# Query products of a latent attention on column halves and quarters of TensorE, rotated four heads at a time

**Profiler page.** One profiled execution on the slowest core, in us unless ns is written; L12 is line 12 of the kernel. 1 busy time (PEld: TensorE's weight loads), 2 busy tenths in 40 slices (PEclk: granted clock), 3 DMA queues, 4 the chain that ended last, 5 costly groups with the idle time before them and its releaser, 6 DMA issues. The chain is left out here.

```text
span 2329.1 us, 28490 instructions
## 1 busy us (share of the span) xinstructions
PE 2127.1 (91%) x11572; PEld 1220.6 (52%) x11572; DVE 708.6 (30%) x1558; ACT 523.0 (22%) x1219; POOL 300.2 (13%) x306
## 2 busy tenths in 40 slices
PE   7999999999999999969999898959996999989991
PEld 3446643434545687445555454457754555545550
DVE  1055325343665455452111010151125211101104
ACT  2123221122553145112212112130001212121111
POOL 0000000221332311101111111031000111111101
PEclk9999998999999999979999999979997999999996
DMA  9315242222002222159999999962134999999993
GB/s 345 131 56 185 93 171 91 87 94 72 1 24 90 91 76 76 25 214 395 426 423 423 425 423 416 402 256 90 37 117 176 364 424 424 422 423 424 422 404 137
DMA packets 100664, 545.97 MB, mean 234 GB/s; under 512 B 13376, under 2 KB 27497, under 8 KB 66586
## 3 DMA queue, kind: packets, MB, share of 16 engines
q1 hardware_dynamic: 80950, 504.17, 53.7%
q0 software_dynamic: 19232, 39.56, 4.8%
q10 hardware_dynamic: 340, 0.28, 0.0%
HBM read 538.86 MB, written 28.94 MB: 244 GB/s over the span
## 5 line engine op out<-in xcount | busy, mean ns | idle before, releaser
L751 PE MATMUL ps<-arena,ring 128*128 128x512 f32 (+10 forms) x1968 | 589.9, 460 | 10.6 <-DVE arena L2181 2.2
L751 PEld LDWEIGHTS ps<-arena,ring 128*128 128x128 f32 (+2 forms) x1968 | 354.7, 191 | 233.9 <-issue 192.9
L1210 PE MATMUL ps<-ring,arena 128*64 128x256 f32 x3296 | 375.2, 384 | 6.1 <-ACT arena L1634 3.2
L1210 PEld LDWEIGHTS ps<-ring,arena 128*64 128x64 f32 x3296 | 233.9, 138 | 127.6 <-issue 4.6
L832 PE MATMUL ps<-ring,arena 128*128 128x512 f32 (+1 forms) x560 | 248.1, 600 | 4.9 <-ACT arena L1600 2.6
L1223 PE MATMUL ps<-ring,arena 128*64 128x512 f32 x880 | 206.0, 611 | 26.6 <-DMA ring<-in_moe_w_down_dram 26.6
L2287 DVE SCALAR_TENSOR_TENSOR arena<-arena,ps 128x256 f32<-128x256 f32 x78 | 32.8, 421 | 565.2 <-ACT arena L1644 565.2
L1210 PE MATMUL ps<-arena 128*64 128x256 f32 x1696 | 192.6, 381 | 0.0
L2564 POOL DMA_INDIRECT assignment_rows<-arena x78 | 81.6, 1046 | 797.1 <-ACT arena L1650 754.3
L832 PEld LDWEIGHTS ps<-ring,arena 128*128 128x128 f32 (+1 forms) x560 | 102.3, 186 | 137.7 <-issue 136.7
L1210 PEld LDWEIGHTS ps<-arena 128*64 128x64 f32 x1696 | 119.4, 137 | 60.5
(11 more groups left out here) (312 smaller groups left out, 1825.3 us busy)
## 6 DMA issues: line engine op xcount, KB each, us to landing
ring<-in_moe_w_down_dram SPq DMA_DIRECT2D x45, 2048.0 KB, 27.9
ring<-in_moe_w_up_dram SPq DMA_DIRECT2D x44, 2048.0 KB, 30.8
ring<-in_moe_w_gate_dram SPq DMA_DIRECT2D x43, 2048.0 KB, 25.9
arena<-in_moe_w_gate_dram SPq DMA_DIRECT2D x21, 2048.0 KB
arena<-in_moe_w_up_dram SPq DMA_DIRECT2D x20, 2048.0 KB
arena<-in_moe_w_down_dram SPq DMA_DIRECT2D x19, 2048.0 KB
ring<-in_ada_w_dram SPq DMA_DIRECT2D x12, 2048.0 KB, 8.7
ring<-in_a_w_in_dram SPq DMA_DIRECT2D x12, 1536.0 KB, 11.6
```

The costliest lines, as they stand in the source:

```text
L751: ins = pe.matmul(dst, w, m, start=i == 0, stop=i == len(pairs) - 1)
L1210: ins = pe.matmul(ps[CAP * i:CAP * (i + 1), bank_, 256 * j:256 * (j + 1)], rows_t[:, k, :], w[:, k, 256 * i:256 * (i + 1)], start=k == 0, ...
```

**Starting point.**

- median of 3 runs: 2330.11 us (2327.92 to 2335.69)
- the profiled execution's own time: 2330.78 us
- span of the profile: 2329.1 us
- TensorE busy: 2127.1 us, 91%
- VectorE busy: 708.6 us, 30%
- ScalarE busy: 523.0 us, 22%
- GpSimd busy: 300.2 us, 13%
- first and last start of a score product of the second attention: 563.1 and 724.8 us

**Computes.**

```python
N_HEADS_B, QK_NOPE_DIM, QK_ROPE_DIM, V_HEAD_DIM = 16, 64, 32, 64
Q_LORA_RANK, KV_LORA_RANK = 256, 128
# cq: (512, 256) and ckv: (512, 128), both after an RMS norm; kr: (512, 32), rotated
q  = (cq @ b_w_uq).reshape(512, 16, 64 + 32)        # per head: q_nope, q_rope
kv = (ckv @ b_w_ukv).reshape(512, 16, 64 + 64)      # per head: k_nope, v
q_rope = q_rope * cos + half_swapped(q_rope) * sin  # by position
s = (q_nope @ k_nope.T + q_rope @ kr.T) * 96 ** -0.5
y = softmax(s) @ v                                  # then gated, and b_w_out
```

**Patch.** The query product of a head is split in two. `qn` now makes the 64 plain features of two heads, each on one half of TensorE's columns, and `qr` makes the 32 rotated features of four heads, each on one quarter. The four rotated parts lie under each other on 128 partitions (`q_rope`), are shuffled by one VectorE instruction and rotated by three GpSimd instructions, and ScalarE then copies each head's 32 rows into its query tile (`rope_out`). In the loop, `qr` (for every second pair) and the keys come in a pair's unit 1, the queries in unit 3, and the copies of the rotated rows in units 5 and 6.

```diff
--- before.py
+++ after.py
@@ -228,11 +228,10 @@
     j += [f"fac_{c}" for c in range(9)]
     j += [f"outA_{t}" for t in range(NT)]
     j += [f"lat_{c}" for c in range(4)] + ["rms0", "rms1"] + ["gateb1", "sgB_0", "sgB_1"] + [f"vB_{t}" for t in range(NT)]
-    for h in range(4):
-        j += [f"qn_{h}"] + [f"kn_{h}"] * (h % 2 == 0)
+    j += ["qr_0", "kn_0", "qn_0", "kn_2", "qn_2"]
     j += [f"sgB_{c}" for c in range(2, DC)]
-    for h in range(4, HB):
-        j += [f"qn_{h}"] + [f"kn_{h}"] * (h % 2 == 0)
+    for h in range(4, HB, 2):
+        j += [f"qr_{h}"] * (h % 4 == 0) + [f"kn_{h}", f"qn_{h}"]
     j += [f"outB_{t}" for t in range(NT)]
     for c in range(DC):
         j += [f"uy_{c}", f"ux_{c}"] + ([f"ra_{c - 1}", f"ri_{c - 1}"] if c else [])
@@ -274,9 +273,9 @@
     return 2 * (u // 8) + u % 2, u % 8 // 2
 
 
-def head_ahead(u, at):
-
-    return 2 * (u // 8 + 1) + at.index(u % 8) if u >= 8 and u // 8 < HB // 2 - 1 and u % 8 in at else None
+def pair_ahead(u, at):
+
+    return 2 * (u // 8 + 1) if u >= 8 and u // 8 < HB // 2 - 1 and u % 8 == at else None
 
 
 def build(nc, a, out):
@@ -356,6 +355,7 @@
         qB = [at(R0 + 4096 + 512 * i, S) for i in range(4)]
         kB = [at(R0 + 8192 + 512 * i, S) for i in range(4)]
         q_swap = at(R0 + 10240, S)
+        q_rope = at(R0 + 12288, S)
         krB = at(R0 + 6144, S)
         latB = at(R0 + 6656, 3 * S).rearrange("p (c t) -> p c t", t=S)
         rot = at(R0 + 11264, 2 * S).rearrange("p (c t) -> p c t", t=S)
@@ -468,7 +468,7 @@
         lnp_in, row_cols_in = sem("lnp_in"), sem("row_cols_in")
         half_out = sem("half_out")
         lat_sq, lat_ready, rms_sd = (sem(n) for n in ("lat_sq", "lat_ready", "rms_sd"))
-        q_swapped, qr_ready, kr_ready = (sem(n) for n in ("q_swapped", "qr_ready", "kr_ready"))
+        q_swapped, rotated, qr_ready, kr_ready = (sem(n) for n in ("q_swapped", "rotated", "qr_ready", "kr_ready"))
         bd_in = [sem(f"bd_in{i}") for i in range(2)]
         xc_ready, gelu_sq, gelu_in, gelu_th = (sem(n) for n in ("xc_ready", "gelu_sq", "gelu_in", "gelu_th"))
         route_ready = sem("route_ready")
@@ -597,7 +597,7 @@
                 "win_a": lambda: f"qkv{s[1]}_{(2, 5, 9)[s[0]]}" if s[0] < 3 else f"sgA_{3 * s[1] + 2}",
                 "wout_a": lambda: "outA_3",
                 "win_b": lambda: ("lat_3", "sgB_3", "sgB_7")[s],
-                "ukv": lambda: "kn_14", "uq": lambda: "qn_15",
+                "ukv": lambda: "kn_14", "uq": lambda: "qn_14",
                 "wout_b": lambda: "outB_3",
                 "lru_in": lambda: f"{'ux' if s > 1 else 'uy'}_{3 + 4 * (s % 2)}",
                 "lru_out": lambda: "outC_3",
@@ -1074,17 +1074,29 @@
                 for h, b in enumerate((b0, b1)):
                     ins = pe.matmul(b, latB[:, 2, P * t:P * (t + 1)], wv[:, 8 * h:8 * h + 8, 1, :], start=True, stop=True)
                 end(ins)
-            def qn_kn(h):
-                b0, _ = begin(f"qn_{h}")
-                end(product(b0[0:QW, :], [(wq[:, k, QW * h:QW * (h + 1)], latB[:, k, :]) for k in range(2)]))
-                if h % 2 == 0:
-                    b0, _ = begin(f"kn_{h}")
-                    for i in range(2):
-                        ins = pe.matmul(b0[64 * i:64 * i + 64, :], wv[:, h + i, 0, :], latB[:, 2, :], start=True, stop=True)
-                    end(ins)
-
-            for h in range(4):
-                qn_kn(h)
+            def q_parts(name, h, heads, lo, hi):
+                b0, _ = begin(name)
+                n = hi - lo
+                for k in range(2):
+                    for i in range(heads):
+                        w = wq[:, k, QW * (h + i) + lo:QW * (h + i) + hi]
+                        ins = pe.matmul(b0[n * i:n * i + n, :], w, latB[:, k, :], start=k == 0, stop=k == 1)
+                end(ins)
+
+            def keys(h):
+                if h % 4 == 0:
+                    q_parts(f"qr_{h}", h, 4, NOPE, QW)
+                b0, _ = begin(f"kn_{h}")
+                for i in range(2):
+                    ins = pe.matmul(b0[64 * i:64 * i + 64, :], wv[:, h + i, 0, :], latB[:, 2, :], start=True, stop=True)
+                end(ins)
+
+            def queries(h):
+                q_parts(f"qn_{h}", h, 2, 0, NOPE)
+
+            for h in (0, 2):
+                keys(h)
+                queries(h)
             for c in range(2, DC):
                 sg_b_job(c)
 
@@ -1098,6 +1110,7 @@
                         taken(pe, "vB_3")
                     pe.wait_ge(qr_ready, h + 1)
                     taken(pe, f"kn_{h - h % 2}")
+                    taken(pe, f"qn_{h - h % 2}")
                 pe.wait_ge(scores_read, U - 1)
                 b = ps[:, 4 + U % 2, :]
                 pe.matmul(b, qB[h % 4][0:QW, P * t:P * (t + 1)], kB[h % 4][0:QW, :], start=True, stop=True)\
@@ -1124,8 +1137,10 @@
             for u in range(NUB + 4):
                 if u < NUB:
                     scores_b(u)
-                if head_ahead(u, (1, 3)):
-                    qn_kn(head_ahead(u, (1, 3)))
+                if pair_ahead(u, 1):
+                    keys(pair_ahead(u, 1))
+                if pair_ahead(u, 3):
+                    queries(pair_ahead(u, 3))
                 if 2 <= u < NUB + 2:
                     turn_probs(NUA + u - 2, scores_sb, 512)
                 if u >= 4:
@@ -1560,23 +1575,33 @@
             for t in range(NT):
                 done(act, f"vB_{t}")
                 free(act.activation(halves(vB[:, t, :]), job_pair(f"vB_{t}"), ACT.Copy), f"vB_{t}")
-            def qn_kn_out(h):
-                name = f"qn_{h}"
+            def pair_out(name, to, h):
                 done(act, name)
                 if h >= 4:
                     act.wait_ge(scores_ready, NUA + 8 * (h // 2 - 1))
-                free(act.activation(qB[h % 4][0:QW, :], job_bank(name)[0:QW, :], ACT.Copy), name)
-                if h % 2 == 0:
-                    name = f"kn_{h}"
-                    done(act, name)
-                    mark(act.activation(kB[h % 4][0:NOPE, :], job_bank(name)[0:NOPE, :], ACT.Copy))
-                    settle()
-                    free(act.activation(kB[h % 4 + 1][0:NOPE, :], job_bank(name)[NOPE:P, :], ACT.Copy), name)
-
-            for h in range(4):
-                qn_kn_out(h)
+                mark(act.activation(to[h % 4][0:NOPE, :], job_bank(name)[0:NOPE, :], ACT.Copy))
+                settle()
+                free(act.activation(to[h % 4 + 1][0:NOPE, :], job_bank(name)[NOPE:P, :], ACT.Copy), name)
+
+            def keys_out(h):
+                if h % 4 == 0:
+                    done(act, f"qr_{h}")
+                    act.wait_ge(qr_ready, h)
+                    free(act.activation(q_rope, job_bank(f"qr_{h}"), ACT.Copy), f"qr_{h}")
+                pair_out(f"kn_{h}", kB, h)
+
+            def rope_out(h):
+                act.wait_ge(rotated, h // 4 + 1)
+                r = ROPE * (h % 4)
+                act.activation(qB[h % 4][NOPE:QW, :], q_rope[r:r + ROPE, :], ACT.Copy).then_inc(qr_ready, 1)
+
+            for h in (0, 2):
+                keys_out(h)
+                pair_out(f"qn_{h}", qB, h)
             for c in range(2, DC):
                 silu_tanh(f"sgB_{c}", sgB[:, c, :])
+                if c >= 4:
+                    rope_out(c - 4)
             for u in range(NUB + 2):
                 if u < NUB:
                     U = NUA + u
@@ -1584,8 +1609,13 @@
                     act.wait_ge(pt_ready, U - 2)
                     act.activation(scores_sb[U % 3], ps[:, 4 + U % 2, :], ACT.Exp, bias=nmax[:, 4 + U % 4:5 + U % 4],
                                    scale=SCALE_B, accum_out=dsum[:, U % 4:U % 4 + 1]).then_inc(scores_read, 1)
-                if head_ahead(u, (1, 3)):
-                    qn_kn_out(head_ahead(u, (1, 3)))
+                if pair_ahead(u, 1):
+                    keys_out(pair_ahead(u, 1))
+                if pair_ahead(u, 3):
+                    pair_out(f"qn_{pair_ahead(u, 3)}", qB, pair_ahead(u, 3))
+                for i in range(2):
+                    if pair_ahead(u, 5 + i):
+                        rope_out(pair_ahead(u, 5 + i) + i)
                 if u >= 2:
                     pt_copy(NUA + u - 2, pt_b)
             turn_copy(2, 4)
@@ -2113,10 +2143,10 @@
 
             def swap_q(h):
 
-                taken(vec, f"qn_{h}")
+                taken(vec, f"qr_{h}")
                 if h:
-                    vec.wait_ge(qr_ready, h)
-                vec.stream_shuffle(q_swap[NOPE:QW, :], qB[h % 4][NOPE:QW, :], SWAP).then_inc(q_swapped, 1)
+                    vec.wait_ge(rotated, h // 4)
+                vec.stream_shuffle(q_swap, q_rope, SWAP).then_inc(q_swapped, 1)
 
             def scores_max_b(U):
                 vec.wait_ge(scores_ready, U + 1)
@@ -2134,8 +2164,7 @@
                 vec.scalar_tensor_tensor(oT_b[:, pair - 9, :], ps[:, (7, 3)[pair % 2], :], 0.5, sgB[:, pair - 9, :],
                                          ALU.mult, ALU.mult).then_inc(o_copied, 1)
 
```

(20 more changed lines are left out.)

**Effect.** The edit hardly moved the run time (-0.13%).

The changed kernel took 2329.78 us (median of 20 runs, 2326.48 to 2331.45) against 2331.93 us for the kernel before (20 runs): a ratio of 0.9987, 95% interval 0.9981 to 0.9993. So it is faster by 0.13%, some 3 us (1.6 to 4.4; the two medians alone differ by 2.2), which is within 0.3%.

The account below looks back on a forecast made before the run. TensorE was taken to set the pace in the second attention's score loop, with query products paid in full. Terms 6 + 2 - 2.5 gave 5.5 us less: 2324.5 us, range 2318 to 2334.

Parts of the forecast that it names:

- the query products: Second attention's score loop, TensorE: query products on column parts save 6 us, 4.8 in the loop and 1.2 ahead.
- fewer GpSimd operations: Score loop: rotations fall from 36 to 9 operations, so VectorE's normalisations slow less and TensorE waits less; 2 us saved.
- new copies on ScalarE: Score loop: 32-row copy per head, near 0.59 us, before transposes PV awaits; six stalls of about 0.4, 2.5 us lost.
- the price of what was removed: TensorE: sixteen query products of four instructions go, 1.88 us each in the loop; 7.5 us per four heads.
- The price of what was added: TensorE, per four heads: 5.9 us, from about 1.9 per pair's unrotated queries and about 2.1 for the rotated product.
- The way to slower: TensorE: quarters overlap only in twos, 3.8 us each, 7 us gain lost; copies stall heads 0.6; 2339 us; slower 0.10.

**Why the prediction was right on the time, and where its sum was off.**

The forecast was 5.5 us less than 2330.1: 6 from the query products, 2 from fewer GpSimd operations, minus 2.5 for new copies on ScalarE. The time of 2329.78 us lay in its range of 2318 to 2334, 5.3 above the 2324.5 it named, and within 0.3% was the outcome to which it gave the largest chance. The kernel became 0.13% faster (interval 0.07% to 0.19%), about 3 us, so the gain was overstated. The direction and the kind of each term held; the sizes didn't: the query products brought 1.8 us less than forecast and the copies cost 1.2 more, while GpSimd brought 2.0 more. That this made up for two thirds of the other two errors was luck.

**The main cause of the small gain: a new wait took the place of the one removed.** Before, one unit of each pair lasted 2.75 us instead of 2.08, because GpSimd's operations slowed a VectorE normalisation to about 1.47 us; six pairs, 4.0 us. With GpSimd's operations cut to 8 of 512 positions in the kernel before, every such unit fell to 2.08 and the loop by 4.0 us. After the change that unit is 2.08, but the unit before it rose to 2.69: six times 0.61, 3.7 us. ScalarE's new 0.63 us copy of rotated rows stands between an exponential and the copy of transposes that the next PV product needs. Moved behind that copy, in the changed kernel, it cost nothing: the loop fell by 3.6 us and the kernel took 0.9966 of the time before, against 0.9987 for the change as it was.

**The new copies, forecast at 2.5 us: mechanism right, size 3.7.** The forecast said a copy near 0.59 us, in one of two places without slack, six stalls of about 0.4 us. The place and the six held: the other copy of a pair stands ahead of a PV product that needs no newer transposes. Only the size was off; nearly the whole copy showed, 0.61 us.

**GpSimd, forecast at 2 us: too small, and not simply due to fewer operations.** The stall that went was worth 4.0 us. But with the rotation done head by head again in the changed kernel, which puts 36 operations into the loop in place of 9, the loop stayed at 157.7 us (it takes 158.85 in the changed kernel's profile, 1.1 of them from a fall of the clock), although six normalisations again took 1.25 to 1.34 us. Three of them fell into the unit that waited for ScalarE anyway, the other three into a unit with the keys' product. With the wait for ScalarE removed as well, the same 36 operations cost 1.8 us. So rotating four heads at once is worth nothing in the kernel as changed, and 1.8 us in one with the ScalarE order mended. The other 2.2 of the 4.0 us then come, by difference, from where the rotations fall: a group of four heads in every second pair, instead of two heads in each.

The Trainium skill, "GPSIMD Engine Reference", section Specifications, says that GpSimd's SBUF interfaces are shared with VectorE, with contention when VectorE's instruction runs in a 2-port mode or has two SBUF inputs. The traces agree that there is contention for this tensor_scalar: 0.49 us alone, up to 1.48 beside GpSimd's work.

**The query products, forecast at 4.8 us in the loop and 1.2 ahead: 2.9 and 1.3.** The step that failed is the price of what was removed. The forecast divided busy time by count: 1.88 us for one head's product, 7.5 for four heads. The 1.88 includes an end that the next product overlaps; the unit with such a product is only 3.80 - 2.08 = 1.72 us longer, 6.9 for four heads. The price of what was added came out at the 5.9 us per four heads of the forecast, by two errors that cancel: a pair's product on halves costs 4.10 - 2.08 = 2.02 where 1.9 was forecast, and the rotated parts of four heads 5.10 - 3.24 = 1.86 where 2.1 was. A pair's jobs went from 4.6 to 4.1 us, 0.48 saved where 0.8 was forecast. Ahead of the loop, from the first of these products to the first score it took 563.12 - 512.69 = 50.4 us before and 564.13 - 514.99 = 49.1 after.

Why does a pair's product on halves cost 2.02 us when one head's at full width cost 1.72, though the halves run side by side? Because of entering and leaving the column parts. With the same queries as one full-width product the unit fell by 0.30 us, to what one head's product had cost, with all copies in place. The same eight instructions on halves took 1.71 us before another product on halves and 1.87 before one at full width, where no weight load ran ahead; and a score product before them gave way 0.09 us later. The Trainium skill, "TensorEngine Tiling (Array Packing)", section Key Properties, says that a change of tiling mode drains TensorE; the trace agrees, with 0.16 us on leaving the halves and 0.09 on entering.

**The way to slower, quarters that overlap only in twos, didn't come.** Forty-eight instructions on quarters took 5.8 us together, at 598 ns each.

**The sum with the measured terms:** 2.9 + 1.3 + 4.0 - 3.7 = 4.5 us, at the edge of the measured 1.6 to 4.4. In the profiled execution of the changed kernel a stretch of 2.5 us at half clock took back another 1.1 us. Over its 20 runs, the four with a mean granted clock of 0.957 or 0.958 took 2326.5 to 2327.5 us and the sixteen at 0.954 to 0.956 took 2327.7 to 2331.5, so part of the spread goes with the clock. Why the clock falls in some runs stays open, and so does the rest of the difference. Profiled executions also differ where the change does nothing: the first query product started at 512.69 to 514.99 us in the seven profiles, at 512.69 and 514.24 in the two that make it head by head, and at 513.08 to 514.99 in the others.

**What to carry to other kernels.**

Price a product in a pipelined loop by the distance between the starts of its neighbours with and without it, not by its busy time over its count. Going to column parts and back isn't free: it cost 0.30 us a time here, so where the work can be laid out at full width instead, that was the cheaper form. On an engine that works in program order, put new work behind the instruction that another engine awaits, even when the engine has time to spare: ScalarE was busy for 101.8 of 155 us of this loop. Two waits in one unit hide each other: removing or adding one shows nothing until the other is gone.

**What the runs showed of the hardware that was not expected.**

Four products on column quarters ran fully side by side: sixteen instructions of 512 positions added 1.86 us to a unit, where four instructions at full width added 1.72. GpSimd's elementwise operations took 1.26 to 1.45 us over 32 partitions and over 128 alike. The granted clock fell to 0.50, which is 1.2 GHz, for 2.5 us in one profile, soon after a TensorE wait of 1.47 us that six other profiles show with the clock at 1.00.
